# Splitting 640 token columns 128 + 512 instead of 320 + 320 between the two matmuls of a weight block

## The chip, the cores and the metric

One core of a Trainium2 chip runs the whole program. The metric is the device time of one execution in microseconds (us). All data are in fp32 or in rounded fp32 (fp32r), a form of fp32 that TensorE multiplies in one pass.

## The reference

One inference step of a two-layer hybrid backbone on 128 context tokens and 512 latent tokens (640 together), model width 1024. Every layer is: half SwiGLU, token mixers, half SwiGLU, each behind an RMS norm with a shift, a scale and a gate computed from a conditioning vector.

```python
def swiglu(h, w1, w2):
    gate, up = jnp.split(h @ w1, 2, axis=-1)
    return (jax.nn.silu(gate) * up) @ w2
```

The mixers of layer 0 are retention and RWKV-7, those of layer 1 mLSTM and attention; each pair is surrounded by an input projection and an output projection. The linear layers (`h @ w`) take most of the time: per layer two SwiGLUs with 1024 x 5632 and 2816 x 1024 weights, the projections, and one map of the conditioning vector with 1024 x 9216 weights ("ada").

## The kernel before

Activations lie transposed: 128 partitions hold 128 features, the 640 tokens are the free dimension, the 128 context tokens (`PROMPT`) ahead of the 512 latent ones (`SAMPLE`). A linear layer goes through the output features in blocks of 128. For each block the weights come by DMA (issued by SyncE, SP) into a ring of four buffers; ScalarE (ACT) rounds them to fp32r (`w_hi`, L302) and VectorE (DVE) computes the remainder (`w_lo`, L307), two blocks ahead. The activations are split in the same way into `h_hi` and `h_lo` (or `g_hi`, `g_lo`).

TensorE then runs `linear` (L1617). For each of the 8 or 11 input blocks k it adds up three products: w_hi x h_hi, w_hi x h_lo and w_lo x h_hi. A matmul's output must stay in one bank of PSUM (512 fp32 columns), so the 640 columns take two matmuls per product, `LEFT` (L1641) and `RIGHT` (L1642). Each matmul instruction of the source loads its 128x128 weights itself: the trace shows one LDWEIGHTS per MATMUL.

```python
for weights, acts in ((w_h, hi), (w_h, lo), (w_l, hi)):
    start, stop = first and weights is w_h and acts is hi, last and weights is w_l
    pe.matmul(left, weights, acts[:, k, LEFT], start=start, stop=stop)
    mm = pe.matmul(right, weights, acts[:, k, RIGHT], start=start, stop=stop)
```

`pair(s)` (L215) gives the two outputs: they meet at the border of two banks, so that a reader sees 640 columns in one run. Four such sets (8 banks) are in use in turn; readers are ACT (L1780, L1795) and DVE (L1929, L1949). In the first block of a stage behind a norm, TensorE waits at each k for `h_lo` of that k (L1895, DVE), which comes out of the norm's chain.

Other users of `LEFT`, `RIGHT` and `pair` run in plain fp32, which the trace shows as two instructions per matmul: the sums of squares of each norm (L1682, L1683, weights all ones) and the head norms of the mixers (L362, L363, L728, L729, L859, L860, L864, L865, L1454, L1455). The RWKV mixer has many small fp32 matmuls: with full 128x128 weights and 128 columns (L784, L799), with 64 columns (L812, L813, L823), and with 64 weight columns (L842, L843). The ada map has 2 weight columns and 512 moving columns (L1662).

The order of the work is written out by hand with semaphores; there is no planner. `stepped` (L310) calls the splits of later blocks and the readers of each block; `tiles_done` counts finished blocks of TensorE, `split_ready` split weights, `free_dve` and `free_act` read outputs.

Of the kernel before, what the change touches and what calls it, by code (L numbers as in the profile page):

```python
# [25 lines left out]
SEQ, DEC_SEQ, PAST = 128, 512, 128  # L26
NT = SEQ + DEC_SEQ
# [13 lines left out]

PROMPT = slice(0, SEQ)
SAMPLE = slice(SEQ, NT)
LEFT = slice(0, NT // 2)
RIGHT = slice(NT // 2, NT)


PROJECTIONS = ("ret", "rwkv", "mlstm", "att")
# [80 lines left out]
def build(nc, w, x_in, consts_in, params_in, lora_in, st, outs):  # L129
# [23 lines left out]
    with ExitStack() as ctx:  # L153
# [43 lines left out]
        ps = ctx.enter_context(nc.psum_tensor("ps", [P, 8 * 512], F32))  # L197

        def C(name, rows=P):
            a, b = cat[name]  # L200
            return cst[0:rows, a:b]
# [13 lines left out]
        def pair(s):  # L215

            at = 1024 * s + 512
            return ps[:, at - NT // 2:at], ps[:, at:at + NT // 2], ps[:, at - NT // 2:at + NT // 2]

        def bank(b, lo=0, hi=512):  # L220
            return ps[:, 512 * b + lo:512 * b + hi]
# [134 lines left out]
        def tensor_head_norm(pe, q, src, table, tmp):  # L356
            for stage, go, done in ((src, None, hn_mean), (tmp, hn_sq, hn_var)):
                for b in range(4):
                    if go is not None:
                        pe.wait_ge(go, 4 * q + b + 1)  # L360
                    pr, sa, _ = pair(b)
                    pe.matmul(pr, table, stage[:, b, LEFT], start=True, stop=True)  # L362
                    pe.matmul(sa, table, stage[:, b, RIGHT], start=True, stop=True).then_inc(done, 1)  # L363

# [11 lines left out]
        def vector_head_norm(dve, turn, q, src, tmp, n, eps, weight):  # L376
            for b in range(4):
                dve.wait_ge(hn_mean, 4 * q + b + 1)
                dve.scalar_tensor_tensor(out=src[:, b, :], in0=pair(b)[2], scalar=-1.0 / n, in1=src[:, b, :],
                                         op0=ALU.mult, op1=ALU.add).then_inc(hn_cent, 1)  # L380
            for b in range(4):
                dve.wait_ge(hn_var, 4 * q + b + 1)
                dve.tensor_scalar(tmp[:, b, :], pair(b)[2], 1.0 / n, eps, ALU.mult, ALU.add).then_inc(hn_ms, 1)
            for b in range(4):
                dve.wait_ge(hn_root, 4 * q + b + 1)
                last = dve.scalar_tensor_tensor(out=src[:, b, :], in0=src[:, b, :], scalar=prm(weight, b),
                                                in1=tmp[:, b, :], op0=ALU.mult, op1=ALU.mult)
            turn(last)
# [315 lines left out]
        def tensor_rwkv(pe):  # L704
# [20 lines left out]
            for b in range(4):  # L725
                pe.wait_ge(rw_ksq, b + 1)
                left, right, _ = pair(b)
                pe.matmul(left, C("ones64"), rw_ktmp[:, b, LEFT], start=True, stop=True)  # L728
                pe.matmul(right, C("ones64"), rw_ktmp[:, b, RIGHT], start=True, stop=True).then_inc(rw_ksum, 1)  # L729
            pe.wait_ge(rw_kroot, 4)  # L730
# [125 lines left out]
            for b in range(4):  # L856
                pe.wait_ge(rw_bonus, b + 1)
                left, right, _ = pair(b)
                pe.matmul(left, C("ones64"), rw_p[:, b, LEFT], start=True, stop=True)  # L859
                pe.matmul(right, C("ones64"), rw_p[:, b, RIGHT], start=True, stop=True).then_inc(rw_bsum, 1)  # L860
            for b in range(4):
                pe.wait_ge(rw_badd, b + 1)
                left, right, _ = pair(b)
                pe.matmul(left, lora[:, 2, b * P:(b + 1) * P], rw_p[:, 13, LEFT], start=True, stop=True)  # L864
                pe.matmul(right, lora[:, 2, b * P:(b + 1) * P], rw_p[:, 13, RIGHT], start=True, stop=True)\  # L865
                  .then_inc(rw_g, 1)
# [580 lines left out]
        def tensor_attention(pe):  # L1447
            pe.wait_ge(proj_ready, RET_BLOCKS + RWKV_BLOCKS + MLSTM_BLOCKS + ATT_BLOCKS)
            for b in range(6):
# [3 lines left out]
                left, right, _ = pair(b % 3)  # L1453
                pe.matmul(left, C("ones64"), at_tmp[:, b, LEFT], start=True, stop=True)  # L1454
                pe.matmul(right, C("ones64"), at_tmp[:, b, RIGHT], start=True, stop=True).then_inc(at_ss, 1)  # L1455
            for c in range(NCH):
# [152 lines left out]
        def _(pe):  # L1609
# [7 lines left out]
            def linear(layer, name, n, k_blocks, hi, lo, last_k=None, ready=None):  # L1617
# [9 lines left out]
                def one(i, u):  # L1627
# [4 lines left out]
                    for k in range(k_blocks):  # L1632
# [6 lines left out]
# [4 lines that stand above are left out]
                    mm.then_inc(tiles_done, 1)  # L1643
# [463 lines left out]
```

## Time and profile before

| what | value |
|---|---|
| median of 2 runs | 4126.62 us (4125.4 to 4127.85) |
| span of the profiled execution | 4137.0 us, 10.4 us above the median; no other time is given for that execution |
| busy share of the span: PE, weight loads, DVE, ACT, POOL | 91%, 80%, 32%, 25%, 3% |
| HBM | 63 GB/s over the span |

The page lists busy times per engine, the chain of waits that ended last, and groups of instructions by line; the timeline lists instructions with their starts. A matmul's recorded duration runs from its start to a modelled end and overlaps the next one's; the distance of two starts is what one costs in a stream. Where a wait came ahead of a matmul, its weight load is shown with the same start.

### The profile page before, as it was taken

The page shows a single profiled execution, that of the slowest core. Times are in us where ns is not written, and L with a number is a line of the kernel's source. Part 1 is how long each engine was busy: PE and PEld are TensorE (multiplying, and loading weights), DVE is VectorE, ACT ScalarE, POOL GpSimd, SP SyncE. Part 2 cuts the span into 40 slices and gives each one's busy share as a digit, 9 for nine tenths or more (in the row PEclk, how much of TensorE's full clock was granted, in tenths as well). Part 3 has the DMA queues.
Part 4 walks back from the last instruction along what each step waited for, and adds up shares of the span by engine and source line. Part 5 has one row for each costly group of instructions (what it writes and reads, how often), then busy time and mean ns, then how long its engine had stood idle before and what let it go on. Part 6 is the DMA issues. An engine that isn't in the chain of part 4 may idle for free.

```text
span 4137.0 us, 55727 instructions
## 1 busy us (share of the span) xinstructions
PE 3759.4 (91%) x23133; PEld 3302.6 (80%) x23133; DVE 1314.0 (32%) x1934; ACT 1020.0 (25%) x1377; POOL 129.5 (3%) x153
## 2 busy tenths in 40 slices
PE   8899998887999999789999999999897769899998
PEld 1499998777777777689999628999897666799998
DVE  0222223345444443532222103222223434332222
ACT  0231222223111111223222013212223524332121
POOL 0000000001111110000000000000000100000000
PEclk9999999878878887789999999999997888999999
DMA  8422221020000000012222472222120010222221
GB/s 310 154 77 70 71 77 46 21 61 11 3 3 1 1 1 1 19 58 72 76 66 80 141 262 60 77 61 85 53 61 8 3 39 1 72 61 82 61 81 47
DMA packets 67754, 262.01 MB, mean 63 GB/s; under 512 B 7744, under 2 KB 7872, under 8 KB 67360
## 3 DMA queue, kind: packets, MB, share of 16 engines
q1 hardware_dynamic: 66240, 251.84, 19.1%
q0 software_dynamic: 1376, 8.20, 0.5%
q8 instruction: 103, 1.69, 0.2%
q14 instruction: 35, 0.29, 0.0%
HBM read 256.20 MB, written 3.81 MB: 63 GB/s over the span
## 4 chain that ended last, share of the span: by engine, by line
PE 84%; DVE 9%; ACT 3%; DMA 2%; issue 1%; POOL 0%; DVEq 0%; SPq 0%; ACTq 0%; POOLq 0%
PE ps L1641 28%; PE ps L1642 28%; PE ps L1662 5%; PE ps L799 3%; PE ps L784 2%; DMA ring<-w_ada 2%; PE ps L833 1%; PE ps L834 1%; PE ps L764 1%; PE ps L1498 1%; DVE normed L1908 1%; DVE w_mem L1030 1%; DVE h_lo L1895 1%; PE ps L813 1%; PE ps L812 1%
## 5 line engine op out<-in xcount | busy, mean ns | idle before, releaser
L307 DVE TENSOR_TENSOR w_lo<-ring,w_hi 128x1024 fp32r<-128x1024 f32 (+1 forms) x307 | 401.4, 1309 | 1885.5 <-ACT w_hi L302 1885.5
L1641 PE MATMUL ps<-h_hi,w_hi 128*128 128x320 f32 x1944 | 614.9, 316 | 127.2 <-DVE h_lo L1895 60.9
L302 ACT ACTIVATE w_hi<-ring 128x1024 fp32r<-128x1024 f32 (+1 forms) x307 | 345.3, 1126 | 1548.3 <-PE ps L1642 1530.3
L1642 PE MATMUL ps<-h_hi,w_hi 128*128 128x320 f32 x1944 | 607.6, 313 | 0.0
L1642 PE MATMUL ps<-h_lo,w_hi 128*128 128x320 f32 x1944 | 607.6, 313 | 0.0
L1641 PE MATMUL ps<-h_hi,w_lo 128*128 128x320 f32 x1944 | 607.5, 313 | 0.0
L1641 PE MATMUL ps<-h_lo,w_hi 128*128 128x320 f32 x1944 | 607.3, 312 | 0.0
L1642 PE MATMUL ps<-h_hi,w_lo 128*128 128x320 f32 x1944 | 606.9, 312 | 0.0
L1641 PEld LDWEIGHTS ps<-h_hi,w_hi 128*128 128x128 f32 x1944 | 371.1, 191 | 144.2 <-issue 78.9
L1642 PEld LDWEIGHTS ps<-h_hi,w_hi 128*128 128x128 f32 x1944 | 371.8, 191 | 0.0
L1641 PEld LDWEIGHTS ps<-h_lo,w_hi 128*128 128x128 f32 x1944 | 371.2, 191 | 0.0
L1641 PEld LDWEIGHTS ps<-h_hi,w_lo 128*128 128x128 f32 x1944 | 371.1, 191 | 0.0
L1642 PEld LDWEIGHTS ps<-h_hi,w_lo 128*128 128x128 f32 x1944 | 371.0, 191 | 0.0
L1642 PEld LDWEIGHTS ps<-h_lo,w_hi 128*128 128x128 f32 x1944 | 370.8, 191 | 0.0
L1662 PE MATMUL ps<-ring,scond 128*2 128x512 f32 x576 | 254.3, 599 | 19.9 <-DMA ring<-w_ada 18.0
L1641 PE MATMUL ps<-g_hi,w_hi 128*128 128x320 f32 x704 | 221.9, 315 | 41.4 <-DVEq L1932 41.4
L1662 PEld LDWEIGHTS ps<-ring,scond 128*2 128x2 f32 x576 | 46.9, 85 | 225.8 <-issue 138.7
L1642 PE MATMUL ps<-g_lo,w_hi 128*128 128x320 f32 x704 | 220.4, 313 | 0.0
L1641 PE MATMUL ps<-g_lo,w_hi 128*128 128x320 f32 x704 | 220.4, 313 | 0.0
L1642 PE MATMUL ps<-g_hi,w_hi 128*128 128x320 f32 x704 | 220.4, 313 | 0.0
L1641 PE MATMUL ps<-g_hi,w_lo 128*128 128x320 f32 x704 | 220.1, 313 | 0.0
L1642 PE MATMUL ps<-g_hi,w_lo 128*128 128x320 f32 x704 | 219.5, 312 | 0.0
(335 smaller groups left out, 4819.3 us busy)
## 6 DMA issues: line engine op xcount, KB each, us to landing
ring<-w_ada SPq DMA_DIRECT2D x144, 512.0 KB, 4.5
ring<-w_up0a SPq DMA_DIRECT2D x44, 512.0 KB, 3.6
ring<-w_up0b SPq DMA_DIRECT2D x44, 512.0 KB, 3.6
ring<-w_up1a SPq DMA_DIRECT2D x44, 512.0 KB, 3.6
ring<-w_up1b SPq DMA_DIRECT2D x44, 512.0 KB, 3.6
ring<-w_down0a SPq DMA_DIRECT2D x16, 704.0 KB, 4.1
ring<-w_down0b SPq DMA_DIRECT2D x16, 704.0 KB, 4.1
ring<-w_down1a SPq DMA_DIRECT2D x16, 704.0 KB, 4.1
```

The lines of the kernel that those rows point to most:

```text
L302: act.activation(w_hi[:, n % SPLITS, 0:cols], ring[:, r, 0:cols], ACT.Copy).then_inc(high_ready, 1)
L307: dve.tensor_tensor(w_lo[:, n % SPLITS, 0:cols], ring[:, r, 0:cols], w_hi[:, n % SPLITS, 0:cols].bitcast(F32), ALU.subtract).then_inc(spli ...
L764: ins = pe.transpose(bank(4 * g + 2, q * P, q * P + P), rw_t[:, g, q, :], C("ident"))
L784: ins = pe.matmul(bank(4 * g, q * P, q * P + P), rw_abt[:, g, q, :], rw_t[:, g, q, :], start=True, stop=True)
L799: ins = pe.matmul(bank(4 * g + 1, q * P, q * P + P), rw_tt[:, g, q, :], rw_q[:, g, q, :], start=True, stop=True)
L812: pe.matmul(out, rw_ar[lo:lo + HS, n % 2, b, 0, :], rw_s[lo:lo + HS, d, b, :], start=True, stop=False)
L813: ins = pe.matmul(out, rw_mk[:, g, q, 0, :], rw_v[:, c, hd * HS:hd * HS + HS], start=False, stop=True)
L833: pe.matmul(out, rw_s[lo:lo + HS, d, b, :], rw_ar[lo:lo + HS, n % 2, b, 1, :], start=True, stop=False)
L834: pe.matmul(out, rw_u[:, hd, :], rw_mb[:, g, q, 1, :], start=False, stop=False)
L1641: pe.matmul(left, weights, acts[:, k, LEFT], start=start, stop=stop)
L1642: mm = pe.matmul(right, weights, acts[:, k, RIGHT], start=start, stop=stop)
L1662: mm = pe.matmul(ps[0:2, at:at + 512], scond[:, k, :], ring[:, r, half * 512:(half + 1) * 512], start=(k == 0), stop=(k == DB - 1))
```

## The change

The two column ranges become the context tokens and the latent tokens, and the outputs are placed accordingly, still meeting at a border of banks. All users of `LEFT`, `RIGHT` and `pair` follow. Nothing else changes.

```diff
-LEFT = slice(0, NT // 2)
-RIGHT = slice(NT // 2, NT)
+LEFT, RIGHT = PROMPT, SAMPLE
...
             at = 1024 * s + 512
-            return ps[:, at - NT // 2:at], ps[:, at:at + NT // 2], ps[:, at - NT // 2:at + NT // 2]
+            return ps[:, at - SEQ:at], ps[:, at:at + DEC_SEQ], ps[:, at - SEQ:at + DEC_SEQ]
```

NT is 640, SEQ 128, DEC_SEQ 512.

## Rows read from the trace of the kernel before

**Rows 1.** The page's busy times: us, share of the span, instructions.
```profile
PE 3759.4 (91%) x23133; PEld 3302.6 (80%) x23133; DVE 1314.0 (32%) x1934; ACT 1020.0 (25%) x1377; POOL 129.5 (3%) x153
```

**Rows 2.** The page's chain that ended last, by engine and by line.
```profile
PE 84%; DVE 9%; ACT 3%; DMA 2%; issue 1%; POOL 0%; DVEq 0%; SPq 0%; ACTq 0%; POOLq 0%
PE ps L1641 28%; PE ps L1642 28%; PE ps L1662 5%; PE ps L799 3%; PE ps L784 2%; DMA ring<-w_ada 2%; PE ps L833 1%; PE ps L834 1%; PE ps L764 1%; PE ps L1498 1%; DVE normed L1908 1%; DVE w_mem L1030 1%; DVE h_lo L1895 1%; PE ps L813 1%; PE ps L812 1%
```

**Rows 3.** Groups: line, shapes, count | busy us, mean ns | idle before, releasers.
```profile
L1641 PE MATMUL ps<-h_hi,w_hi 128*128 128x320 f32 x1944 | 614.9, 316 | 127.2 <-DVE h_lo L1895 60.9 <-DVE w_lo L307 50.4 <-DVEq L1954 15.7
...
L302 ACT ACTIVATE w_hi<-ring 128x1024 fp32r<-128x1024 f32 (+1 forms) x307 | 345.3, 1126 | 1548.3 <-PE ps L1642 1530.3 <-DMA ring<-w_rwkv 9.3 <-DMA ring<-w_att 8.4
...
L1641 PE MATMUL ps<-g_hi,w_hi 128*128 128x320 f32 x704 | 221.9, 315 | 41.4 <-DVEq L1932 41.4
...
L799 PE MATMUL ps<-w_mem 128*128 128x128 f32 x960 | 122.2, 280 | 2.4 <-DVE w_mem L1023 2.4
```

**Rows 4.** Windows: length, busy us (count) per engine, granted clock, DMA share, GB/s.
```profile
210.00:290.00 80.00, 80.00 (x548) 80.00 (x547) 24.05 (x24) 28.43 (x30) 0.00 (x0) 1.00 0.25 72
...
400.00:500.00 100.00, 96.08 (x639) 95.85 (x639) 25.32 (x28) 19.99 (x22) 0.00 (x0) 0.97 0.21 63
...
184.30:184.90 0.60, 0.60 (x4) 0.57 (x3) 0.60 (x3) 0.23 (x1) 0.00 (x0) 0.50 0.00 0
...
1061.79:1065.10 3.31, 3.31 (x16) 3.31 (x16) 0.00 (x0) 0.00 (x0) 0.00 (x0) 0.50 0.00 0
```

**Rows 5.** Timeline of PE in a linear stage: start us, us of the entry, instruction.
```profile
500.12 0.31 PE L1642 MATMUL ps<-h_hi,w_hi 128*128 128x320 f32 x1
500.27 0.31 PE L1641 MATMUL ps<-h_lo,w_hi 128*128 128x320 f32 x1
```

**Rows 6.** Timeline of PE in a first block, half clock.
```profile
184.27 0.47 PE L1642 MATMUL ps<-h_lo,w_hi 128*128 128x320 f32 x1
184.54 0.47 PE L1641 MATMUL ps<-h_hi,w_lo 128*128 128x320 f32 x1
```

**Rows 7.** Timeline of PE in a first block, full clock: two steps of k.
```profile
177.72 0.42 PE L1641 MATMUL ps<-h_hi,w_hi 128*128 128x320 f32 x1 [0.16 <-DVE h_lo L1895]
177.97 0.31 PE L1642 MATMUL ps<-h_hi,w_hi 128*128 128x320 f32 x1
178.12 0.31 PE L1641 MATMUL ps<-h_lo,w_hi 128*128 128x320 f32 x1
...
179.69 0.41 PE L1641 MATMUL ps<-h_hi,w_hi 128*128 128x320 f32 x1 [0.83 <-DVE h_lo L1895]
```

**Rows 8.** Timeline of PE in the RWKV mixer, 16 matmuls in one entry.
```profile
1061.72 3.67 PE L823 MATMUL ps<-rest,w_mem 128*128 128x64 f32 x16
```

**Rows 9.** Line L823: ns min/median/max, first and last start, shape.
```profile
L823 PE MATMUL ps<-rest,w_mem x160: 421/421/474, 1061.7 to 1702.8; 128*128 128x64 f32 x160
```

**Rows 10.** Timeline of PE in the RWKV mixer, 64 weight columns.
```profile
1433.01 0.34 PE L842 MATMUL ps<-rest,w_mem 128*64 128x64 f32 x4
1433.12 0.34 PE L843 MATMUL ps<-h_mem,w_mem 128*64 128x64 f32 x4
```

**Rows 11.** Timeline of PE in the RWKV mixer, 128 weight columns, 128 moving ones.
```profile
1236.43 2.05 PE L799 MATMUL ps<-w_mem 128*128 128x128 f32 x16 [0.34 <-DVE w_mem L1023]
```

**Rows 12.** Window of L799 alone: PE and PEld busy (count), granted clock, DMA share, GB/s.
```profile
1236.50:1238.10 1.60, 1.60 (x15) 1.60 (x16) 1.00 0.00 0
```

**Rows 13.** Timeline of PE in a norm; from the first to the last start are 20 matmuls.
```profile
160.68 0.70 PE L1683 MATMUL ps<-h_mem,cst 128*128 128x320 f32 x2
...
166.06 0.70 PE L1683 MATMUL ps<-h_mem,cst 128*128 128x320 f32 x2
```

**Rows 14.** Timeline of PE in the RWKV mixer, 64 moving columns, full clock.
```profile
1053.86 0.43 PE L812 MATMUL ps<-rest,w_mem 64*128 64x64 f32 x2
1054.22 0.43 PE L813 MATMUL ps<-h_mem 128*128 128x64 f32 x2
```

**Rows 15.** The chain in order of time, in the ada stage: start us, us, what.
```profile
78.92 27.75 PE ps L1662 x64
```

## The prediction

> **What bounds the kernel now.** I read the busy times first: TensorE (PE) is busy for 91% of the span, its weight loads (PEld) for 80%, and no other engine for more than 32% [rows 1]. A busy PE need not be the limit, so the chain of waits comes next: 84% of the time that ended last is PE, and the two matmul lines of `linear`, L1641 and L1642, hold 28% each [rows 2], which is 0.56 x 4137 = 2317 us. The groups of instructions say how many there are: 1944 + 704 weight blocks of 128x128 per product and half, three products, two halves [rows 3], so 2648 x 3 = 7944 pairs of matmuls, each pair 320 + 320 columns. 2317 us / 7944 = 292 ns per pair. ACT, which prepares the weights, waits 1530 us for L1642 [rows 3]: the splits are early, PE is what everyone waits for. So this change touches the bound directly: what it does to one pair is multiplied by nearly 7944.
>
> **What one pair costs now.** In an undisturbed 80 us 548 matmuls stand, overlapping records included, at granted clock 1.00, 2.4 GHz [rows 4]; that is (80 + 0.31) / 548 = 146.6 ns from start to start, and the timeline shows the same step of about 0.15 us [rows 5]. A matmul's recorded 0.31 us is latency; the step is the price. 320 columns at 2.4 GHz are 133.3 ns, so a step has 13.3 ns more: 32 cycles. At granted clock 0.50, 1.2 GHz, the step is 0.27 us [rows 4, 6], and 320 / 1.2 = 266.7: there hardly anything is added. The pair: 2 x 146.6 = 293 ns at full clock.
>
> **The change, part by part.** No instruction is added or removed, and a pair keeps 640 columns. Three things move: the legs become 128 and 512 columns, the left output takes a quarter of its bank, the right one a whole bank. Readers still take one run of 640 columns, so DVE and ACT keep their shapes and times.
>
> If a leg cost its columns plus a constant, the sum would not move. The question is the weight load, because each leg loads its 128x128 block again (six loads per block for three products). How long is a load that nothing hides? After a wait, the first step of a burst goes from 177.72 to 177.97, 250 ns, the later ones are about 146 [rows 7]: the load adds 104 ns, near 256 cycles (106.7 ns), two per weight column. In steady state it hides under the matmul before it, since 133 > 107. A leg of 128 columns streams for 53.3 ns and cannot hide 107. What happens when a matmul is shorter than the next load? L823 is the nearest row: full 128x128 weights and 64 moving columns in fp32 of two cycles per column, 128 cycles of streaming. Sixteen take 3.67 us at half clock [rows 4, 8], less the last one's 0.42 [rows 9]: (3.67 - 0.42) / 15 = 217 ns, about 256 cycles (213 ns), though 128 cycles are only 107 ns there. So the load sets the step. Short streams are not slow by themselves: L842 and L843, 64 columns with half as many weight columns, stand four in about 0.115 us, partly side by side [rows 10]. And the load is not much longer than 256 cycles: L799, load 256 and stream 256, takes 2.05 us for sixteen at full clock [rows 11, 12], less the last one's 0.28 [rows 3] and the first load's 0.107: 1.66 / 15 = 111 ns per step.
>
> The 128 leg. Lower bound: the load and the smallest extra that a row has. That row is the norm's: 20 fp32 matmuls of 640 cycles from 160.68 to 166.06, 269 ns each against 266.7, an extra of 2.3 [rows 13]; so 106.7 + 2.3 = 109 ns. Upper bound: L812 and L813, 64 columns with full-width weights and alternating row counts, stand 0.36 us apart per two [rows 14], 180 ns each; with load and stream wholly one after the other it is 107 + 53 = 160 ns, and the rest is taken for the change of rows, which this product has not. I take 256 + 32 cycles = 120 ns, nearest to L799's 111.
>
> The 512 leg. The load of the next 128 leg hides under it. Lower bound 213.3 + 2.3 = 216 ns; the ada matmuls, 512 columns of two cycles, take 27.75 us for 64, 434 ns, half of which is 217 [rows 15]. Upper bound: if the extra grows with the columns, 146.6 / 320 x 512 = 234.6 ns. I take 512 + 32 cycles = 226.7 ns, the same 32 cycles that this product's own row has.
>
> The pair: 120 + 226.7 = 346.7 ns, 832 cycles for 704 before, +53.4 ns. Bounds: 109 + 216 = 325 (+32) and 160 + 234.6 = 394.6 (+101). If the 146.6 are already the load's own limit in this product (107 plus 40 ns of handing over, which at half clock would hide: 213 + 40 < 267), the 128 leg costs 146.6 and the pair 373 (+80).
>
> What lies beside other work: in the first block after each of the six norms PE waits for h_lo at each of 8 k steps; steps are 1.97 us apart and its six matmuls fill about one [rows 7]. 6 x 8 x 3 = 144 pairs lengthen inside that wait at no cost; 7800 remain. The waits for w_lo (50 us) and for DVE's queue at L1932 (41 us) [rows 3] come where a stage begins, each behind a chain of other engines that starts once PE has stopped; they neither go nor grow. Nothing else has to hurry: the splits and the ring get more time per block, so no transfer becomes late. The clock is full for 97 to 100% of the linear stretches [rows 4]; at 1.2 GHz a pair goes from 2 x 266.7 = 533 ns to 256 / 1.2 + 512 / 1.2 = 640 ns, so at most some 2% of the pairs (150) pay 107 instead of 53: +8 us.
>
> The norms and head norms (fp32, two passes per leg): four passes of 269 ns, 1076, become 2 x 111 + 2 x 429 = 1080, under 1 us in all. I count nothing; bounds 0 to 3 us.
>
> **Sum.** 7800 x 53.4 ns = 416 us, + 8 = 424 us. On the profiled span 4137 + 424 = 4561; the measured median lies 10.4 us (0.3%) below that span, so 4126.6 + 424, about 4550 us. Bounds: 7800 x 32 ns = 250, about 4376 us; 7800 x 101 + 8 = 796, 4923 us; with 80 ns, 4126.6 + 632, about 4759 us.
>
> **Rivals.** (a) *The loads run more than one ahead.* Two loads need 213 ns, a pair streams for 267, so a queue that holds two sets of waiting weights would let the load for the 512 leg happen under the previous 512 leg. It decides from the point where a leg's load can start before the matmul ahead of it has started. Then, with 32 cycles per leg, the pair stays 293 ns: no change, 4127 us. And if the 13 ns come from a load that presses on a 320-column stream, and vanish, it is 53.3 + 213.3 + 2 x 2.3 = 271 ns, -22 x 7800 = -172 us, 3955 us, faster. For it: the sums fit, and the extra is absent at half clock. Against it: in L823 only one load is ever hidden at a time, though there the sum of the loads is the limit too, so it does not rule this out.
>
> The Trainium skill, page "TensorE: Matmul & The Clock Gate", section "Back-to-back issue gap", gives a warm gap of N / 2.4 + 2.5 ns, whatever the split: for 128 + 512 an estimate of 271.6 ns and so of some 3958 us, which is this faster case. The trace disagrees already at 320 columns, where the rule makes 135.8 and the row 146.6, while the norm's pass of 640 cycles agrees with it.
>
> (b) *Short legs lose the one-pass rate.* The product's operands are rounded fp32, one cycle per column here; no row has it at fewer than 320 columns. If 128 columns ran like plain fp32, two passes of 111 ns, the pair would be 222 + 227 = 449, +156 x 7800 = 1217, about 5344 us. For it: every short matmul in this trace is plain fp32 at that price. Against: nothing in the step at 320 shows such an edge.
>
> (c) *The clock falls.* At 184.27 the steps are those of half clock, after block steps in which PE waited for h_lo for 0.83 of 1.97 us [rows 6, 7]; L823, which streams in half of its cycles, stands at half clock too [rows 4, 8]. The changed pair streams in 640 of 832 cycles. Held at 1.2 GHz, a pair is 640 ns: +347 x 7800, about 6830 us. Against: L799, with load and stream equal, kept the full clock [rows 12].
>
> **How the numbers follow.** The load-bound pair between 325 and 380 ns: 0.77, and 346.7 in it. The same up to 395 ns: 0.04. (b) 0.07, (c) 0.02. (a) without gain 0.06, (a) with gain 0.04. A measurement here tells some 2%, 83 us or 10.6 ns per pair, from no change: faster 0.04, same 0.06, slower 0.90. The range goes from 4370 (just under the lower bound) to 4800 (86 ns per pair, past the 4759 of the longer handing over) and holds about 0.8.
>
> **What would show it.** Right: in linear stretches starts alternate between about 120 ns after a 128 leg and 227 after a 512 leg; about 231 pairs instead of 273 in 80 us; PE's idle sum before L1641 a little lower; ACT's wait for L1642 longer; norm steps unchanged; the whole difference in L1641 and L1642 of the chain. Steps of 56 and 216 would show (a), 222 and 227 (b), a granted clock near 0.5 in linear stretches (c). Wrong in size: a 128 leg of 147 means that the load, not the stream, set the old step; a 512 leg of 235 that the extra grows with the columns.

## The result, and the profile after

The changed kernel takes 4502.0 us (median of 2 runs, 4497.8 to 4506.2) against 4126.6: ratio 1.0905, 95% interval 1.0885 to 1.0926, so 365 to 382 us slower. 4550 was forecast, range 4370 to 4800. The profiled spans are 4495.9 and 4137.0 us, a difference of 359.

The page of the changed kernel (linear's two matmuls are now at L1640 and L1641, one line higher than before): busy times, then the chain by engine and by line, then groups.

```profile
PE 4124.4 (92%) x23133; PEld 3322.7 (74%) x23133; DVE 1311.9 (29%) x1934; ACT 1021.2 (23%) x1377; POOL 129.9 (3%) x153
...
PE 85%; DVE 9%; ACT 3%; DMA 1%; issue 1%; POOL 0%; DVEq 0%; SPq 0%; ACTq 0%; POOLq 0%
PE ps L1641 49%; PE ps L1640 11%; PE ps L1661 5%; PE ps L798 2%; PE ps L783 2%; DMA ring<-w_ada 1%; PE ps L1682 1%; PE ps L832 1%; PE ps L833 1%; PE ps L1497 1%; DVE normed L1907 1%; DVE w_mem L1029 1%; PE ps L743 1%; PE ps L812 1%; DVE h_lo L1894 1%
...
L301 ACT ACTIVATE w_hi<-ring 128x1024 fp32r<-128x1024 f32 (+1 forms) x307 | 345.5, 1127 | 1882.7 <-PE ps L1641 1865.9
L1640 PE MATMUL ps<-h_hi,w_hi 128*128 128x128 f32 x1944 | 441.2, 227 | 121.7 <-DVE h_lo L1894 56.3
```

Beside [rows 1 to 3]: the counts are the same, DVE's and ACT's busy times too. The two lines of `linear` now hold 60% of the chain, 0.60 x 4495.9 = 2698 us against 2317, +381, by shares that the page rounds to whole per cents. ACT waits 336 us longer for TensorE. PE's idle time before the first leg fell from 127.2 to 121.7 us: the little that hid in the wait for h_lo. So the loss looks to be in the steps of TensorE, in this one loop; a run below that changes the norms alone confirms it.

The timeline of PE in a linear stage at full clock, and a stretch at half clock of the same kernel:

```profile
299.78 0.44 PE L1641 MATMUL ps<-h_hi,w_hi 128*128 128x512 f32 x1
300.06 0.22 PE L1640 MATMUL ps<-h_lo,w_hi 128*128 128x128 f32 x1
300.12 0.44 PE L1641 MATMUL ps<-h_lo,w_hi 128*128 128x512 f32 x1
300.40 0.22 PE L1640 MATMUL ps<-h_hi,w_lo 128*128 128x128 f32 x1
300.46 0.44 PE L1641 MATMUL ps<-h_hi,w_lo 128*128 128x512 f32 x1
...
365.04 0.31 PE L1640 MATMUL ps<-g_lo,w_hi 128*128 128x128 f32 x1
365.14 0.73 PE L1641 MATMUL ps<-g_lo,w_hi 128*128 128x512 f32 x1
365.68 0.31 PE L1640 MATMUL ps<-g_hi,w_lo 128*128 128x128 f32 x1
```

Windows of the same kernel (length, busy us and count of PE, PEld, DVE, ACT, POOL, granted clock, DMA share, GB/s):

```profile
365.30:367.50 2.20, 2.20 (x8) 1.91 (x8) 0.00 (x0) 0.00 (x0) 0.00 (x0) 0.50 0.14 56
236.00:316.00 80.00, 80.00 (x472) 70.36 (x471) 20.04 (x20) 22.62 (x24) 0.00 (x0) 1.00 0.22 66
```

A pair takes 0.34 us at full clock: two pairs from 299.78 to 300.46. By the window, a record is 0.33 us on average and (80 + 0.33) / 472 = 170.2 ns per leg, 340 ns per pair, against 293 [rows 4, 5]. At half clock it is 640 ns, 365.04 to 365.68, the 256 + 512 cycles of the forecast; there 320 + 320 took two steps of 0.27 us [rows 6]. The sum: 7800 x 47 ns = 367 us, + the forecast's 8 for the half clock = 375 us, beside a measured 375 by the medians and 359 by the spans. That it meets the first to the microsecond is chance: the two measures themselves are 16 us apart.

But the starts don't stand where the forecast put them. The step after a 128 leg is 0.06 us, not 0.12, the one after a 512 leg 0.28, not 0.227. Read plainly, the short leg is cheap and the wide leg dear. That reading was the first to be tested.

### The profile page after: what moved, and what is told of

It is laid out like the page before. It is cut to its first block, busy times and chain, and to the rows that moved or that the text cites. A ratio compares the mean times of both kernels' runs of the same rounds, so it can differ in the third digit from the quotient of the medians.

```text
span 4495.9 us, 55727 instructions
## 1 busy us (share of the span) xinstructions
PE 4124.4 (92%) x23133; PEld 3322.7 (74%) x23133; DVE 1311.9 (29%) x1934; ACT 1021.2 (23%) x1377; POOL 129.9 (3%) x153
## 4 chain that ended last, share of the span: by engine, by line
PE 85%; DVE 9%; ACT 3%; DMA 1%; issue 1%; POOL 0%; DVEq 0%; SPq 0%; ACTq 0%; POOLq 0%
PE ps L1641 49%; PE ps L1640 11%; PE ps L1661 5%; PE ps L798 2%; PE ps L783 2%; DMA ring<-w_ada 1%; PE ps L1682 1%; PE ps L832 1%; PE ps L833 1%; PE ps L1497 1%; DVE normed L1907 1%; DVE w_mem L1029 1%; PE ps L743 1%; PE ps L812 1%; DVE h_lo L1894 1%
## 5 line engine op out<-in xcount | busy, mean ns | idle before, releaser
L1641 PE MATMUL ps<-h_hi,w_hi 128*128 128x512 f32 x1944 | 870.9, 448 | 0.0
L1641 PE MATMUL ps<-h_lo,w_hi 128*128 128x512 f32 x1944 | 870.4, 448 | 0.0
L1641 PE MATMUL ps<-h_hi,w_lo 128*128 128x512 f32 x1944 | 869.4, 447 | 0.0
L1640 PE MATMUL ps<-h_hi,w_hi 128*128 128x128 f32 x1944 | 441.2, 227 | 121.7 <-DVE h_lo L1894 56.3
L1640 PEld LDWEIGHTS ps<-h_hi,w_hi 128*128 128x128 f32 x1944 | 375.8, 193 | 140.8 <-issue 81.0
L1640 PE MATMUL ps<-h_lo,w_hi 128*128 128x128 f32 x1944 | 435.8, 224 | 0.0
L1640 PE MATMUL ps<-h_hi,w_lo 128*128 128x128 f32 x1944 | 435.8, 224 | 0.0
L1641 PEld LDWEIGHTS ps<-h_lo,w_hi 128*128 128x128 f32 x1944 | 369.9, 190 | 81.2
L1641 PEld LDWEIGHTS ps<-h_hi,w_lo 128*128 128x128 f32 x1944 | 369.7, 190 | 81.2
L1641 PEld LDWEIGHTS ps<-h_hi,w_hi 128*128 128x128 f32 x1944 | 370.5, 191 | 77.9
L1640 PEld LDWEIGHTS ps<-h_lo,w_hi 128*128 128x128 f32 x1944 | 376.7, 194 | 0.0
L1640 PEld LDWEIGHTS ps<-h_hi,w_lo 128*128 128x128 f32 x1944 | 376.4, 194 | 0.0
L1641 PE MATMUL ps<-g_hi,w_hi 128*128 128x512 f32 x704 | 317.8, 451 | 0.0
L1641 PE MATMUL ps<-g_lo,w_hi 128*128 128x512 f32 x704 | 316.9, 450 | 0.0
L1641 PE MATMUL ps<-g_hi,w_lo 128*128 128x512 f32 x704 | 315.9, 449 | 0.0
L1640 PE MATMUL ps<-g_hi,w_hi 128*128 128x128 f32 x704 | 160.0, 227 | 41.4 <-DVEq L1931 41.4
L1640 PEld LDWEIGHTS ps<-g_hi,w_hi 128*128 128x128 f32 x704 | 137.4, 195 | 43.8 <-issue 43.8
```

## The experiments

Theory L, of the forecast: a weight load takes 256 cycles (107 ns) and hides only under the matmul ahead of it. Theory W: the wide leg itself is dear, since it fills its bank. Theory S: a leg under 256 columns loses the one-pass rate and streams at two cycles per column. In all variants `CUT` is the first column of `RIGHT`, and `pair` is laid out for it.

**The legs in groups of three.** Edit of the changed kernel:

```diff
-for weights, acts in ((w_h, hi), (w_h, lo), (w_l, hi)):
...
-    pe.matmul(left, weights, acts[:, k, LEFT], start=start, stop=stop)
-    mm = pe.matmul(right, weights, acts[:, k, RIGHT], start=start, stop=stop)
+for out, part in ((left, LEFT), (right, RIGHT)):
+    for weights, acts in ((w_h, hi), (w_h, lo), (w_l, hi)):
...
+        mm = pe.matmul(out, weights, acts[:, k, part], start=start, stop=stop)
```

> The three products' 128-column legs first, then their three 512-column legs; same matmuls, same loads. Theory L (a load of 256 cycles that hides only under the matmul before it): a step from one 128 leg to the next is the load, 107 to 120 ns, a step from one 512 leg to the next its columns, 216 to 230 ns, the sum of six legs stays 3 x 340 = 1020 ns and the time about 4500 us. Theory W (the cost sits in the wide leg itself, which fills a whole bank): 60 ns between 128 legs, 280 between 512 legs, and the time 4500 as well. The steps tell them apart, not the time.

Measured: 4519.7 us (one run). The timeline of PE at full clock:

```profile
300.03 0.22 PE L1642 MATMUL ps<-h_hi,w_hi 128*128 128x128 f32 x1
300.09 0.28 PE L1642 MATMUL ps<-h_lo,w_hi 128*128 128x128 f32 x1
300.20 0.27 PE L1642 MATMUL ps<-h_hi,w_lo 128*128 128x128 f32 x1
300.31 0.44 PE L1642 MATMUL ps<-h_hi,w_hi 128*128 128x512 f32 x1
300.59 0.40 PE L1642 MATMUL ps<-h_lo,w_hi 128*128 128x512 f32 x1
300.82 0.39 PE L1642 MATMUL ps<-h_hi,w_lo 128*128 128x512 f32 x1
301.06 0.22 PE L1642 MATMUL ps<-h_hi,w_hi 128*128 128x128 f32 x1
```

This shows how to read a start. From the second 128 leg to the third, and from the third to the first wide leg, it is 0.11 us, twice what 128 columns need: that is the step that L forecast from the load. From wide to wide it is 0.23. The 0.06 stands only after the first short leg, the 0.28 only after the first wide one. All six fit if a recorded start is the moment when the columns of the matmul before have gone in; what a matmul then still waits for its own weights stands inside its own record, and shows in the start of its successor.

The records of the weight loads (PEld) confirm this without any shifting, in the changed kernel itself:

```profile
300.06 0.19 PEld L1641 LDWEIGHTS ps<-h_lo,w_hi 128*128 128x128 f32 x1
300.17 0.19 PEld L1640 LDWEIGHTS ps<-h_hi,w_lo 128*128 128x128 f32 x1
300.40 0.19 PEld L1641 LDWEIGHTS ps<-h_hi,w_lo 128*128 128x128 f32 x1
300.51 0.19 PEld L1640 LDWEIGHTS ps<-h_hi,w_hi 128*128 128x128 f32 x1
```

The load for a wide leg starts with the recorded start of the short leg ahead of it, at 300.06. The load for the next short leg starts at 300.17, 0.05 us after the recorded start of the wide leg, 300.12. So load starts book the wait with the leg that causes it: 0.11 us for a short leg and 0.23 for a wide one. By the load starts in nanoseconds, all such steps at full clock in the changed kernel average 108.4 and 231.3, together the 340 of the pair. W falls: the wide leg is not 280. L's numbers stand for both kinds of legs.

**Half of the weight columns.** The load is halved and the moving columns stay; the first and the last product of a block, 2 of 24 or 33, keep all 128 weight columns. Edit:

```diff
+m = P if start or stop else 64
-pe.matmul(left, weights, acts[:, k, LEFT], start=start, stop=stop)
-mm = pe.matmul(right, weights, acts[:, k, RIGHT], start=start, stop=stop)
+pe.matmul(left[0:m], weights[:, 0:m], acts[:, k, LEFT], start=start, stop=stop)
+mm = pe.matmul(right[0:m], weights[:, 0:m], acts[:, k, RIGHT], start=start, stop=stop)
```

> 128 + 512, but all matmuls of a block except those of the first and of the last product take only 64 of the 128 weight columns, so half of the output features miss most of their sum. L: the load halves to 128 cycles and just hides under 128 columns; 11 of 12 pairs fall from 340 to 287 to 293 ns, -336 to -380 us, 4120 to 4170 us. W and S: the moving columns are the same, 4500 us.

Measured: 4140.7 us (one run). Timeline of PE at full clock:

```profile
300.03 0.22 PE L1642 MATMUL ps<-h_hi,w_lo 128*64 128x128 f32 x1
300.09 0.40 PE L1643 MATMUL ps<-h_hi,w_lo 128*64 128x512 f32 x1
300.32 0.22 PE L1642 MATMUL ps<-h_hi,w_hi 128*64 128x128 f32 x1
300.38 0.39 PE L1643 MATMUL ps<-h_hi,w_hi 128*64 128x512 f32 x1
300.62 0.22 PE L1642 MATMUL ps<-h_lo,w_hi 128*64 128x128 f32 x1
```

With the same moving columns, banks and order, 361 of the 375 us go away with half of the load. The wide leg that fills its bank steps in 0.23 us, the short leg in 0.06. W and S both asked for 4500. This is the run that shows the cause.

The edit also halves the output partitions, so a floor that comes from the output and not from the load would fit the time as well. The load's own length speaks against it. Where TensorE has waited for h_lo, two loads follow each other with no matmul under way at first; first the changed kernel, then this run:

```profile
181.26 0.19 PEld L1640 LDWEIGHTS ps<-h_hi,w_hi 128*128 128x128 f32 x1 [0.63 <-DVE h_lo L1894]
181.37 0.19 PEld L1641 LDWEIGHTS ps<-h_hi,w_hi 128*128 128x128 f32 x1
...
177.74 0.13 PEld L1642 LDWEIGHTS ps<-h_hi,w_hi 128*64 128x64 f32 x1 [1.08 <-DVE h_lo L1896]
177.80 0.14 PEld L1643 LDWEIGHTS ps<-h_hi,w_hi 128*64 128x64 f32 x1
```

The second load can start 0.11 us after the first with 128 weight columns and 0.06 with 64; the medians of some 25 such places at full clock in each run are 108 and 55 ns. The first is the short leg's price in the stream.

**Legs of 192 and 448.** Edit: `CUT = 192`.

> Legs of 192 and 448 columns everywhere. L: 256 + 448 cycles and the 48 to 64 cycles of extra that the pairs of 128 + 512 and of 320 + 320 have, 752 to 768 cycles, 313 to 320 ns per pair, +20 to +27 ns x 7800, 4280 to 4340 us. W (only a leg that fills its bank is dear): 293 ns, 4127 us. Theory S (a leg under 256 columns streams at two cycles per column): 384 + 448 + 48 cycles, 367 ns, about 4700 us.

Measured: 4280.1 us, ratio 1.0371 (1.0341 to 1.0401). The short leg's price is now the load and not its columns (load starts average 108.6 and 204.6 ns), S is out by 420 us, and a wide leg that doesn't fill its bank loses as well.

**The norms alone.** Edit: `linear` and its readers use a second layout that stays at 320 + 320; the norms and head norms use 128 + 512.

> The linear layers and their readers keep 320 + 320; the norms and the head norms alone take 128 + 512. L: 0 to 3 us on 4127. A rival by which the plain fp32 matmuls of the norms carry part of the loss: 10 us or more.

Measured: ratio 1.0003 (0.9991 to 1.0014). The plain fp32 matmuls don't take part. In the changed kernel's norm, each entry holds the two passes of one leg:

```profile
161.87 0.39 PE L1681 MATMUL ps<-h_mem,cst 128*128 128x128 f32 x2
162.09 1.02 PE L1682 MATMUL ps<-h_mem,cst 128*128 128x512 f32 x2
162.95 0.38 PE L1681 MATMUL ps<-h_mem,cst 128*128 128x128 f32 x2
```

Four passes from 161.87 to 162.95 are 1.08 us, as four were before [rows 13]. At two cycles per column, 128 columns are 256 cycles, and the load just fits under them.

**Legs of 256 and 384.** Edit: `CUT = 256`.

> Legs of 256 and 384 columns everywhere: the point where a stream (106.7 ns) just covers the load. Theory L (load of 256 cycles hides only under the matmul before it): nothing exposed, 287 to 294 ns per pair, 4080 to 4135 us, no change. Theory S (short legs at two cycles per column below 256) says the same here. W (a leg that fills its bank): the same. A rival by which the cost grows with any unevenness, in a line from 293 ns at 320 + 320 to 340 at 128 + 512: +15.6 ns, about 4250 us.

Measured: 4128.0 us, ratio 0.9995 (0.9985 to 1.0004): no change, so unevenness in itself costs nothing. Timeline of PE:

```profile
300.06 0.28 PE L1641 MATMUL ps<-h_hi,w_hi 128*128 128x256 f32 x1
300.18 0.34 PE L1642 MATMUL ps<-h_hi,w_hi 128*128 128x384 f32 x1
300.35 0.28 PE L1641 MATMUL ps<-h_lo,w_hi 128*128 128x256 f32 x1
300.47 0.34 PE L1642 MATMUL ps<-h_lo,w_hi 128*128 128x384 f32 x1
```

A window of it, columns as above:

```profile
210.00:290.00 80.00, 80.00 (x547) 80.00 (x547) 24.03 (x24) 27.70 (x29) 0.00 (x0) 1.00 0.25 73
```

256 columns step in 0.12 us, 384 in 0.17 to 0.18, 320 in 0.1466 [rows 4]; the pair is 2 x (80 + 0.31) / 547 = 293.6 ns. Lines rounded to 0.01 us can't tell a constant of 13.3 ns on top of 0.417 ns per column (120 and 173 ns) from an extra that grows with the columns (117 and 176). The starts in nanoseconds can: all steps at full clock in this run average 117.7 and 176.3, so it grows with the columns.

**The order turned round.** Edit: `CUT = 512`.

> The order turned round: 512 columns first, 128 second, the whole bank on the left. L: the load of the next 512 leg waits under the 128 leg as before, pair 340 ns, about 4500 us. A rival by which it matters that the short leg opens a product (its load shares weights with the leg that follows): below 320 ns, under 4350 us.

Measured: 4505.8 us (one run). Which leg opens a product makes no difference.

**Where 13.3 ns per 320-column leg come from.** Two runs on 320 + 320: the narrow weights, and the grouped order, with the edits above.

> 320 + 320 with 64 of the 128 weight columns in all products of a block but the first and the last, so half of the output features miss most of their sum. It asks where the 13.3 ns above 320 columns come from. Theory C (the columns themselves stream at about 0.449 ns instead of 0.417, plus some 2 ns per matmul): 293 ns per pair, 4120 to 4140 us. Theory P (the load presses on the stream above it): 271 to 282 ns, -80 to -160 us.

> 320 + 320 with the three left legs first, then the three right ones: the same loads and columns, but the output bank changes once instead of at every matmul. C: steps stay at 146.7 ns, 4127 us. A rival by which the 13.3 ns come from the change of bank or of moving columns: steps of 136 ns for two out of three, down to 4015 us.

Measured: 4135.0 us (one run) and 4130.3 us, ratio 0.9995 (0.9985 to 1.0006). A window of the first and one of the second, columns as above:

```profile
210.00:290.00 80.00, 80.00 (x547) 74.19 (x546) 22.91 (x24) 27.67 (x29) 0.00 (x0) 1.00 0.26 76
```
```profile
210.00:290.00 80.00, 80.00 (x548) 80.00 (x547) 22.56 (x23) 27.67 (x29) 0.00 (x0) 1.00 0.26 78
```

Both have the 547 or 548 legs of before. Neither the load nor the changing of banks makes the surplus; it belongs to the columns.

**Legs of 224 and 416.** The near side of the kink. Edit: `CUT = 224`.

> Legs of 224 and 416 columns everywhere. The refined theory: at full clock a column of this product takes 1.1 cycles (0.4583 ns), and a leg costs the longer of its columns and the load of the next weights. 224 columns are 102.7 ns, just under the load, 416 columns 190.7. With a load of 106.7 ns (256 cycles) the pair is 297.4 ns, +4 x 7800 = +32 us, about 4160 us. With the 112 ns that a step between two 128 legs shows, 302.7 ns, +73 us, about 4200 us. With nothing exposed (the load shorter than thought), 293.3 ns and 4128 us.

Measured: 4216.2 us, ratio 1.0207 (1.0189 to 1.0224), +85.6 us or 11 ns per pair, so 304 ns. The loads on PE at full clock:

```profile
300.10 0.19 PEld L1642 LDWEIGHTS ps<-h_hi,w_lo 128*128 128x128 f32 x1
300.21 0.19 PEld L1641 LDWEIGHTS ps<-h_hi,w_hi 128*128 128x128 f32 x1
300.41 0.19 PEld L1642 LDWEIGHTS ps<-h_hi,w_hi 128*128 128x128 f32 x1
```

By load starts the short leg averages 108.6 ns, more than the 102.7 of its columns and just what it costs at 128 and 192 columns: that is the load's floor. The wide leg averages 195.1, which is 4 ns above 1.1 cycles per column; this takes the pair past the expected 302.7.

No split that was run beat 320 + 320: with 256 and 320 columns in the smaller leg the time is the same, with 224 and less it rises.

## Why the prediction was right

- **The bound.** Right: the loss is the pair's, times almost all of the 7944 pairs. No other engine became late; the norms gave nothing.
- **The mechanism.** Right, and shown: the load of 256 cycles hides only under the matmul ahead of it (grouped legs, load records, halved weights). L823 at half clock and L799 at full clock [rows 8, 11] were the rows that carried it.
- **The 128 leg, 120 ns.** Too much by 12: by load starts it is 108.4 behind a wide leg, and 0.11 us between short legs, as L799's 111. Adding the product's 32 cycles to a load was the mis-sized step: those cycles belong to columns, and here the load is the longer one.
- **The 512 leg, 226.7 ns.** Too little by 5, and for a wrong reason. The surplus is no 32 cycles per leg. 146.6 / 133.3 is 1.10, and the pair at 256 + 384, 293.6 ns, is 1.10 times the 266.7 of its columns too; this is the forecast's upper bound, 234.6 at 512. By load starts the leg takes 231.3, and 230.6 with the narrow weights, where nothing waits.
- **The pair.** 340 for 346.7, +47 for +53.4 ns: 12 too much and 5 too little, which partly cancel by luck. This is the whole error: 7800 x 6.7 ns = 52 us of 4550, and the measured time lies 48 us below it.
- **Half clock.** 640 ns, as forecast.
- **What would show it.** Wrong in one point: the starts alternate by 60 and 280, not by 120 and 227. The forecast took a start for the beginning of the streaming. By its own list, 60 would have spoken for rival (a); the sum of the two steps doesn't depend on where a wait is booked, and it was right.
- **The rivals.** (a), loads more than one ahead, would have made 293 or 271 ns; the load is paid at every short leg, so it fell. The Trainium skill's warm gap of N / 2.4 + 2.5 ns (page "TensorE: Matmul & The Clock Gate", section "Back-to-back issue gap") gives an estimate of 135.8 at 320 columns where the window makes 146.6, and of 271.6 for 128 + 512 where the pair takes 340; the measurement decides. The same section calls this the gap of an isolated matmul and says that at small N it leaves out the weight load. The forecast passed over this, and the load is what the pair pays here. (b), short legs at plain fp32's rate, falls with the halved weights: 128 columns then step in 0.06 us. (c), the clock: linear stretches kept 1.00, and the mean is 0.924 against 0.915.

## What to carry to other kernels

In all these runs a leg of `linear` pays the longer of its columns and the next weight load: here 108 to 112 ns at full clock for 128 weight columns of 4 bytes. So a rounded-fp32 leg wants about 235 to 245 columns or more, an estimate from 108 to 112 ns at 0.458 ns per column; 224 columns lost 11 ns per pair, 256 lost nothing, and no run lies between. Splitting these 640 columns evenly keeps both legs above that; splitting them by meaning (context and latent tokens) or by the largest permitted leg does not. When one leg looks dear in a timeline, add the steps over a whole period, look at the starts of the weight loads, or reorder the legs, before the blame goes to the leg that carries the wait.

## What was not expected of the hardware

- A column of the rounded-fp32 product takes about 1.1 cycles at full clock (146.6 ns for 320, 293.6 for the 640 of 256 + 384, 231.3 for 512) and 1.0 at half clock (267 ns for 320). Halving the weight load or changing the bank less often left it as it was. Its cause stays open.
- The surplus is not quite even: at exactly 1.1 cycles 416, 448 and 512 columns would take 190.7, 205.3 and 234.6 ns, and by load starts they average 195.1, 204.6 and 231.3. That 512 columns take 230.6 with the narrow weights too speaks against a gain from the wait of the leg ahead. Why the three differ stays open.
